# Expert outputs of a mixture-of-experts layer: from a TensorE scatter to indirect transfers that add to a token table

**Profiler page.** One profiled execution on the slowest core, in us unless ns is written; L12 is line 12 of the kernel. 1 busy time (PEld: TensorE's weight loads), 2 busy tenths in 40 slices (PEclk: granted clock), 3 DMA queues, 4 the chain that ended last, 5 costly groups with the idle time before them and its releaser, 6 DMA issues.

```text
span 1487.1 us, 19398 instructions
## 1 busy us (share of the span) xinstructions
PE 1468.0 (99%) x6950; PEld 1218.2 (82%) x6950; DVE 1167.2 (78%) x962; ACT 946.0 (64%) x835; POOL 37.5 (3%) x69
## 2 busy tenths in 40 slices
PE   7999999999999999999999999999999999999998
PEld 5888888888888888888888888888888888888886
DVE  4575555555567688898998899899889889889887
ACT  5455434334535577777777777777777777777774
POOL 2002000000010000000000000000000000000000
PEclk9989999999999999999999999999999999999999
DMA  9727555555521399999989999999999998999994
GB/s 358 219 83 225 181 194 192 179 194 162 194 86 57 115 371 381 365 348 380 369 305 388 377 342 372 377 337 344 380 368 343 379 373 316 374 377 350 377 378 156
DMA packets 193180, 433.78 MB, mean 292 GB/s; under 512 B 7048, under 2 KB 9344, under 8 KB 193008
## 3 DMA queue, kind: packets, MB, share of 16 engines
q1 hardware_dynamic: 191088, 426.40, 79.6%
q0 software_dynamic: 2048, 6.78, 2.1%
HBM read 432.11 MB, written 1.05 MB: 291 GB/s over the span
## 4 chain that ended last, share of the span: by engine, by line
PE 97%; DVE 1%; issue 0%; ACT 0%; DMA 0%; SPq 0%; DVEq 0%
PE bank L375 29%; PE bank L377 29%; PE bank L376 29%; PE bank L1486 2%; PE bank L1371 1%; PE bank L1314 1%; PE bank L1439 1%; DVE wlo L342 1%; PE bank L1248 1%; PE bank L1603 1%; PE bank L1607 0%; PE bank L1407 0%; PE bank L1382 0%; PE bank L1594 0%; PE bank L1593 0%
## 5 line engine op out<-in xcount | busy, mean ns | idle before, releaser
L342 DVE TENSOR_TENSOR wlo<-raw,whi 128x2048 fp32r<-128x2048 f32 (+1 forms) x404 | 921.9, 2285 | 208.5 <-ACT whi L337 208.1
L337 ACT ACTIVATE whi<-raw 128x2048 fp32r<-128x2048 f32 (+1 forms) x404 | 773.4, 1916 | 407.4 <-PE bank L377 397.1
L375 PE MATMUL bank<-whi,xTh 128*128 128x512 f32 (+1 forms) x1360 | 535.1, 393 | 4.7 <-issue 3.4
L377 PE MATMUL bank<-whi,xTl 128*128 128x512 f32 (+1 forms) x1360 | 527.3, 388 | 0.0
L376 PE MATMUL bank<-wlo,xTh 128*128 128x512 f32 (+1 forms) x1360 | 526.6, 387 | 0.0
L375 PEld LDWEIGHTS bank<-whi,xTh 128*128 128x128 f32 x1360 | 255.9, 188 | 59.1 <-issue 4.5
L377 PEld LDWEIGHTS bank<-whi,xTl 128*128 128x128 f32 x1360 | 255.8, 188 | 53.5
L376 PEld LDWEIGHTS bank<-wlo,xTh 128*128 128x128 f32 x1360 | 256.2, 188 | 49.9
L375 PE MATMUL bank<-whi,gTh 128*128 128x512 f32 x544 | 212.6, 391 | 0.0
L377 PE MATMUL bank<-whi,gTl 128*128 128x512 f32 x544 | 211.8, 389 | 0.0
L376 PE MATMUL bank<-wlo,gTh 128*128 128x512 f32 x544 | 211.7, 389 | 0.0
(11 more groups left out here) (211 smaller groups left out, 635.8 us busy)
## 6 DMA issues: line engine op xcount, KB each, us to landing
raw<-in_expert_w SPq DMA_DIRECT2D x336, 1024.0 KB, 6.7
raw<-in_ffn_w SPq DMA_DIRECT2D x42, 1024.0 KB, 5.0
raw<-in_w_in SPq DMA_DIRECT2D x16, 1024.0 KB, 5.3
raw<-in_w_out SPq DMA_DIRECT2D x8, 1024.0 KB, 7.9
big<-in_cmp_w POOLq DMA_DIRECT2D x4, 1024.0 KB, 8.8
ct<-in_consts SPq DMA_DIRECT2D x1, 1370.0 KB, 14.9
raw<-in_w_in SPq DMA_DIRECT2D x2, 560.0 KB, 17.1
x<-in_x SPq DMA_DIRECT2D x1, 1024.0 KB, 5.0
```

What stands on the lines that cost most here:

```text
L337: nc.scalar.activation(u.hi[:, 0:n], u.raw[:, 0:n], ACT.Copy).then_inc(s_hi, 1)
L342: nc.vector.tensor_tensor(u.lo[:, 0:n], u.raw[:, 0:n], u.hi[:, 0:n].bitcast(F32), ALU.subtract).then_inc(s_lo, 1)
L375: nc.tensor.matmul(o, xh, wh, start=start, stop=False)
L377: return nc.tensor.matmul(o, xl, wh, start=False, stop=stop)
```

**Starting point.**

| quantity | value |
|---|---|
| time, median of 3 runs | 1502.79 us (1498.4 to 1503.03) |
| profiled execution, own time | 1488.97 us |
| its span | 1487.1 us |
| TensorE busy | 1468.0 us (99%) |
| VectorE busy | 1167.2 us (78%) |
| ScalarE busy | 946.0 us (64%) |
| GpSimd busy | 37.5 us (3%) |
| chain that ended last, share of TensorE | 97% |
| DMA, 16 engines, mean over the span | 292 GB/s |

**Reference program.**

```python
def swiglu(x, w1, w3, w2):
    return (jax.nn.silu(x @ w1) * (x @ w3)) @ w2

def moe_swiglu(x, router, w1, w3, w2):
    logits = (x @ router).astype(jnp.float32)
    top_v, top_i = lax.top_k(logits, TOP_K)
    top_w = jax.nn.softmax(top_v, axis=-1)
    gate = jnp.sum(jax.nn.one_hot(top_i, N_EXPERTS, dtype=jnp.float32) * top_w[..., None], axis=-2).astype(x.dtype)
    out = jnp.zeros_like(x)
    for e in range(N_EXPERTS):
        out = out + gate[..., e:e + 1] * swiglu(x, w1[e], w3[e], w2[e])
    return out
...
x = x + moe_swiglu(rms_norm(x, ffn_norm_g[1]), router_w[0], expert_w1[0], expert_w3[0], expert_w2[0])
```

**Change tried.** A table in device memory gets a row for each of the 256 tokens and 128 spare rows. GpSimd fills the token rows from `x` once, before the experts. For experts 0 to 6 ScalarE scales the output, slot by slot, with the gate of the token that sits in the slot, from PSUM into `yg` in SBUF, and GpSimd issues one indirect transfer that adds the 128 rows of 4 KB to the table. The row number and gate of every slot come from four small matmuls for each pair of experts (`slot_stats`: one-hot matrix by a matrix with 4 columns) and four small VectorE operations (`slots_of_pair`). An empty slot goes to a spare row. During expert 7 the table is read back into `x`. Expert 7 is scattered by TensorE as before, and so is the second round.

```diff
+        stat = sb("stat", [P, NT, NE, 4], F32R)
+        slots = sb("slots", [P, 2, 4])
+        table = nc.dram_tensor("table", (S + SLOTS, D), F32, kind="Internal").ap()
+        yg = nc.alloc_sbuf_tensor_at("yg", [P, D], F32, offset=big_at + 4 * D)
...
         @block.gpsimd
+            pool.wait_ge(x_mid, 8)
+            pool.dma_start(table[0:S, :].rearrange("(t p) d -> p t d", p=P), x[:]).then_inc(s_table, 16)
+            pool.dma_start(table[S:, :], x[:, 0, :]).then_inc(s_table, 16)
+
+            def send(e, h):
+
+                pool.wait_ge(yg_ready, 2 * e + 2)
+                pool.wait_ge(s_table, 16 * e + 32)
+                pool.indirect_dma_start(out=table, out_offset=bass.IndirectOffsetOnAxis(ap=row[:, h:h + 1], axis=0),
+                                        in_=yg[:, :], in_offset=None, compute_op=ALU.add).then_inc(s_table, 16)
+
+            for e in range(NE - 1):
+                send(e, e % 2)
+            pool.wait_ge(s_table, 16 * (NE - 1) + 32)
+            pool.dma_start(x[:], table[0:S, :].rearrange("(t p) d -> p t d", p=P)).then_inc(s_back, 16)
...
         @block.scalar, blocks (of one expert)
+                if by_table and follows:
+                    act.wait_ge(slots_ready, 2 * g + 2)
+                    act.wait_ge(s_table, 16 * k + 32)
                 for j in range(2):
                     act.wait_ge(used, base + rounds + FFN_UNITS - 1 + j)
+                    if by_table and follows:
+                        nc.scalar.activation(yg[:, j * FB:(j + 1) * FB], bank[6 + j][:, :], ACT.Copy,
+                                             scale=gslot[:, half:half + 1]).then_inc(yg_ready, 1)
+                        continue
                     nc.scalar.copy(ygh[:, 4 * j:4 * j + 4, :],
                                    bank[6 + j][:, :].rearrange("p (c n) -> p c n", c=4)).then_inc(ygh_ready, 1)
...
         @block.vector, gates_and_flag
                 link(tt(gate[:], ra[:], bc(rsc1[:], 2, NE), ALU.mult))
+                for t in range(NT):
+                    V.tensor_copy(stat[:, t, :, 0:2], bc(C("slot")[:, 2 * t:2 * t + 2], 1, NE)).then_inc(stat_ready, 1)
+                link(V.tensor_copy(stat[:, :, :, 2], gate[:]))
+                tt(stat[:, :, :, 3], gate[:], stat[:, :, :, 2].bitcast(F32), ALU.subtract).then_inc(stat_ready, 1)
...
+            def slots_of_pair(g):
+
+                dve.wait_ge(stat_psum, g + 1)
+                dve.wait_ge(s_table, 32 * g + 32)
+                V.tensor_copy(slots[:], bank[1][:, 0:8].rearrange("p (h n) -> p h n", h=2)).then_inc(slots_step, 1)
+                dve.wait_ge(slots_step, 2 * g + 1)
+                V.scalar_tensor_tensor(rowf[:], slots[:, :, 1], C("slot")[:, 4:5], spread(C("slot")[:, 5:6], 1, 2),
+                                       ALU.mult, ALU.add).then_inc(slots_step, 1)
+                dve.wait_ge(slots_step, 2 * g + 2)
+                tt(row[:], rowf[:], slots[:, :, 0], ALU.add).then_inc(slots_ready, 1)
+                tt(gslot[:], slots[:, :, 2], slots[:, :, 3], ALU.add).then_inc(slots_ready, 1)
...
         @block.vector, blocks
                 split_g(kb, 1)
+                if by_table and half == 0:
+                    slots_of_pair(g)
...
+                if by_table and follows:
+                    rest_unit(dve, Unit(base + FFN_UNITS + 3, rounds))
+                    return
+                if by_table:
+                    dve.wait_ge(s_back, 16)
                 split_y(0)
...
         @block.tensor
+            def slot_stats(g, e):
+
+                pe.wait_ge(stat_ready, NT + 1)
+                for h in range(2):
+                    for t in range(NT):
+                        i = T.matmul(bank[1][:, 4 * h:4 * h + 4], onehot[:, t, h * SLOTS:(h + 1) * SLOTS],
+                                     stat[:, t, ds(e + h, 1), :].rearrange("p a n -> p (a n)"), start=(t == 0), stop=(t == NT - 1))
+                i.then_inc(stat_psum, 1)
...
         @block.tensor, blocks
+                if by_table and half == 0:
+                    slot_stats(g, k)
+                    if last_pair:
+                        turn_onehot()
...
-                pe.wait_ge(ohT_ready, g + 1)
-                scatter(k, half)
-                if follows:
-                    up(base + FFN_UNITS, rounds, 1, 1, xgh[1 - half], xgl[1 - half])
-
-                    pe.wait_ge(sc_done, 4 * (k + 1))
-                    if half == 1:
-                        turn_onehot()
+                if not by_table:
+                    pe.wait_ge(ohT_ready, g - NE // 2 + 2)
+                    scatter(k, half)
+                up(base + FFN_UNITS, rounds, 1, 1, xgh[1 - half], xgl[1 - half])
+                if by_table:
+                    pe.wait_ge(yg_ready, 2 * (k + 1))
+                    return
```

More of the change, by code:

```diff
@@ L70, in const_layout @@
                     ("before", P), ("ones", P), ("iota", P), ("cos", NT * 8), ("sin", NT * 8),
-                    ("ccos", 8), ("csin", 8), ("cmask", NT * CP), ("cvalid", NT * CP), ("blk", NH)):
+                    ("ccos", 8), ("csin", 8), ("cmask", NT * CP), ("cvalid", NT * CP), ("blk", NH), ("slot", 6)):
         out[name] = (at, n)
@@ L116, in const_table @@
     put("mhalf", np.full((P, 8), -0.5))
+    one = np.ones(P)
+    put("slot", np.stack([r, one, r + P, one, -(S + r), S + r], 1))
     return c
@@ L234, in build @@
         flag = sb("flag", [P, 1], I32)
+        stat = sb("stat", [P, NT, NE, 4], F32R)
+        slots = sb("slots", [P, 2, 4])
+        rowf = sb("rowf", [P, 2])
+        row = sb("row", [P, 2], I32)
+        gslot = sb("gslot", [P, 2])
+        table = nc.dram_tensor("table", (S + SLOTS, D), F32, kind="Internal").ap()
         xTf = big[:, 0:KC * S].rearrange("p (c s) -> p c s", c=KC)
@@ L300, in build @@
                                                            sem("scattered"), sem("scatter_added"))
+        stat_ready, stat_psum, slots_ready = sem("stat_ready"), sem("slot_stats"), sem("slots_ready")
+        slots_step = sem("slots_step")
+        yg_ready, s_table, s_back = sem("yg_ready"), sem("table_written"), sem("x_read_back")
         dve_order, pool_order = sem("dve_order"), sem("pool_order")
@@ L456, in _ @@
                 experts(MOE2)
-                sp.wait_ge(sc_done, 4 * 2 * NE)
+                sp.wait_ge(sc_done, 4 * (1 + NE))
             for j in range(2):
                 for t in range(NT):
-                    sp.wait_ge(sc_done, 4 * (NE - 1) + 2 * j + t + 1)
+                    sp.wait_ge(sc_done, 2 * j + t + 1)
                     sp.dma_start(out[t * P:(t + 1) * P, j * FB:(j + 1) * FB], x[:, t, j * FB:(j + 1) * FB]).then_inc(s_out, 16)
@@ L729, in copy_onehot, with blocks @@
             def copy_onehot(g):
-                act.wait_ge(ohT_psum, g + 1)
+                act.wait_ge(ohT_psum, g - NE // 2 + 2)
                 nc.scalar.copy(onehotT[:].rearrange("p h s -> p (h s)"), bank[5][:, :]).then_inc(ohT_ready, 1)
-            def blocks(base, rounds, turns, k, g, half, follows):
+            def blocks(base, rounds, turns, k, g, half, follows, by_table, last_pair=False):
                 kb = k * NFB + NT * NFB
@@ L737, in blocks @@
                     step(base + 4, rounds + (f - 1) * 6, turns + (f - 1), kb + f, 1)
-                if half == 0:
+                if half == 0 and (last_pair or not by_table):
                     copy_onehot(g)
@@ L757, in experts @@
             def experts(base, k0):
+                by_table = k0 == 0
                 split_gathered(k0 // 2, True)
@@ L764, in experts @@
                         blocks(base + h * FFN_UNITS, p * (2 * FFN_UNITS), p * (2 * FFN_UNITS // RAW),
-                               k0 + p * 2 + h, k0 // 2 + p, h, True)
+                               k0 + p * 2 + h, k0 // 2 + p, h, True, by_table)
                 for h in range(2):
-                    blocks(base + (NE - 2 + h) * FFN_UNITS, 0, 0, k0 + NE - 2 + h, k0 // 2 + NE // 2 - 1, h, h == 0)
+                    blocks(base + (NE - 2 + h) * FFN_UNITS, 0, 0, k0 + NE - 2 + h, k0 // 2 + NE // 2 - 1, h, h == 0,
+                           by_table, True)
             experts(MOE, 0)
@@ L1156, in split_gathered, with blocks @@
                                                ALU.subtract).then_inc(xgl_ready, 1)
-            def blocks(base, rounds, k, g, half, e, first_slot, follows):
+            def slots_of_pair(g):
[8 more added lines that the diff above has]
+                tt(gslot[:], slots[:, :, 2], slots[:, :, 3], ALU.add).then_inc(slots_ready, 1)
+            def blocks(base, rounds, k, g, half, e, first_slot, follows, by_table):
                 kb = k * NFB + NT * NFB
@@ L1166, in blocks @@
                 split_g(kb, 1)
+                if by_table and half == 0:
+                    slots_of_pair(g)
                 if follows and half == 1:
-                    dve.wait_ge(ohT_psum, g + 1)
+                    if by_table:
+                        dve.wait_ge(stat_psum, g + 1)
+                    else:
```

(54 more changed lines are left out.)

**After the run.** Run time went down by 0.65%.

With 20 runs of each kernel the change takes 1490.67 us (median; 1478.07 to 1493.8) against 1497.66 us before (1489.36 to 1504.53). The ratio is 0.9935 with a 95% interval of 0.9908 to 0.9962. That goes with the means, which are 9.7 us apart (1497.1 and 1487.4 us); the medians are 7.0 us apart.

The account below looks back on a forecast made before the run. TensorE was taken as the limit through the experts, so what leaves its queue leaves the span: 1502.8 - 12.7 - 1.3 + 2.5 + 0.9 = 1492.2 us. Predicted 1492.5 us, range 1487 to 1503.

Parts of the forecast that it names:

- The scatters: In experts 0 to 6, seven scatters of 8 TensorE matmuls, 1.81 us each, leave the chain of waits: 12.7 us removed.
- VectorE's relief: VectorE loses six operations per expert; as it isn't the limit, nothing was counted for it.
- The turns of the one-hot matrix: On TensorE, three of four turns of the one-hot matrix, 0.44 us each, go: 1.3 us removed.
- The 16 matmuls for the slot numbers: On TensorE, 16 matmuls with 4 columns, each between 0.11 and 0.23 us: 2.5 us added.
- VectorE's four small operations ahead of the experts: Between the gates and the rest of a unit TensorE waits for, four operations of 0.2 us: 0.9 us added.
- The sum: Whole kernel: 1502.8 less 12.7 and 1.3, plus 2.5 and 0.9, gives 1492.2 us.
- The base: Whole kernel before the change: 1502.8 us, the time from which the forecast's terms were taken or to which they were added.
- The strongest way to slower: Adds make loads late or VectorE wait for the last add: 3 us lost per expert, 1513 us; slower had 0.13.
- The delay of 3 us: Weight loads beside an add: a delay of 3 us fits, with 12.2 us for landings of 6.5, at most 8.5.
- The other half: VectorE waits for the last add before forming the next pair's row numbers; part of the 3 us lost per expert.

**Why the prediction was right, and which terms of it were off.**

The forecast was 1492.5 us, about 10 us less than before; measured were 1490.67 us and a ratio of 0.9935 (0.9908 to 0.9962), 9.7 us less by the means. The cause is what TensorE no longer does. It was busy matmul after matmul through the experts, and seven scatters of 8 matmuls left its queue. Below, the experts' stretch runs from the first matmul on expert weights to the end, in the profiled execution: 979.4 us before, 966.9 us after.

- **The scatters, 12.7 us removed.** Right, in mechanism and size. With eight matmuls put back in each of the seven places and all else of the change kept, the stretch of the experts rose from 966.9 to 979.7 us, 12.8 us, and the kernel before had 979.4 us. Eight of them took 1.81 us, as a scatter did.
- **VectorE's relief counted as nothing.** Borne out. With its gate-and-add work of seven experts cut to one column in the kernel before, VectorE was busy 14.5 us less, and the experts' stretch was 979.9 us against 979.4. And with the eight matmuls put back, all of the relief was kept (1144.2 us busy, against 1167.2 before) and nothing of the gain was left.
- **The turns of the one-hot matrix, 1.3 us removed.** Four at 0.44 us became one at 0.52 us: 1.2 us.
- **The 16 matmuls for the slot numbers, 2.5 us added.** Too large: this step failed in its size. The forecast put each between 0.11 and 0.23 us. Four take 0.34 us, 1.4 us in all, or 1.8 us with the 0.12 us by which the matmul behind each four comes late. With 4 columns they pass faster than a turn with 128.
- **VectorE's four small operations ahead of the experts, 0.9 us added.** They took 0.47 us. The forecast added up durations of 0.2 us, and four of them are 0.8 us, not 0.9; in the trace neighbours overlap, and all four start within 0.4 us.
- **The sum.** Removed 12.7 and 1.2, added 1.4 to 1.8 inside the stretch: 12.1 to 12.5 us less, where the profiles show 979.4 - 966.9 = 12.5. With 0.5 us ahead of the stretch the change is worth about 12 us, not 10.
- **The base, 1502.8 us.** That the absolute time came so near is in part luck. TensorE spent 10 us or some 25 us at half clock in each of the two mixers ahead of the experts, in either kernel, which moves the time by some 13 us. The base, the median of three runs, lay in the long group by its time; 20 runs of that kernel gave 1497.66 us. Twelve of the 20 runs after the change fell in the long group as well, so the median did too: 1502.8 less the 12 us that the change is worth is 1490.8, and 1490.67 was measured. In the short group the kernel after takes 1478.6 us, which is below the stated range of 1487 to 1503. The forecast had no term for this.
- **The strongest way to slower, late loads or a late add, 1513 us.** It didn't happen, and the reason given holds: a load has 12.2 us to land before it is needed, behind one of the adds the loads landed after 9.6 us, at most 10.7, and ScalarE never waited for one. The delay of 3 us that the forecast allowed an add is the upper end: against the same stretches of the kernel without adds it was 0.5 to 3.2 us. With the seven adds left out the stretch was 967.2 us, no shorter. But the room is small: behind the last add and beside the read back one load took 12.2 us. With three more adds behind each, the median landing in one such stretch was 13.4 us, ScalarE waited for loads for 46.1 us in all, and the stretch of the experts grew by 18.6 us; the kernel took 1.0136 of the time before (1.0090 to 1.0182). The other half, VectorE waiting for the previous add, was missed by some 6 us: the last add took 12.7 us from GpSimd's start, and the slot rows of a next pair are formed 18.4 us after the start of the add before them.

The Trainium skill, "DMA: Bandwidth & Descriptors", Rules for kernel authors, says that an accumulating DMA reads its destination and writes it later. By that rule each add loads the memory twice. The counts of the profile's page show only the second half: HBM written rose by 3.67 MB with the seven adds (2.62 to 6.29 MB), and HBM read was 433.16 MB with them and without them. If the rule holds here, the 378 GB/s that the profile gives from 766 to 810 us, where an add runs, understates what is asked of the memory. That the adds delay loads by 0.5 to 3.2 us is measured; how much of it is the read isn't.

**What to carry to other kernels.**

Where the chain of waits ran through one engine matmul by matmul, work taken out of its queue came back one for one (12.8 us for 12.7), and relief of an engine beside it came back as nothing. Count the spacing in the queue (0.227 us here), not the 0.39 us that a row of the profile gives for one such matmul. Before traffic is moved onto DMA engines that already look full, compare the time from issue to landing with the time that the ring of buffers leaves, and leave room: one 0.5 MB add per expert was free, four in a row cost 0.9 us for each extra one. Take the gain of a change from the stage that it touches, at like clock, when a stage beside it varies by more than the gain.

**What the runs showed of the hardware.**

- TensorE's granted clock fell from 1.00 to 0.50 once in each mixer of every profile here. In the 10 us before it fell TensorE ran short matmuls, mostly of 32 to 256 columns, with no idle time in its rows. The clock came back after 10 to 14 us in two profiles (the kernel before, and the change with its matmuls put back) and after some 24 to 27 us in the other four, in code that is the same in all six. Within one kernel the times fall in two groups with it: 1490.95 and 1504.4 us for the kernel before. Why it takes long or short isn't shown.
- Full-size matmuls (128x512) start 0.227 us apart at full clock. The Trainium skill, "TensorE: Matmul & The Clock Gate", Back-to-back issue gap, has N / 2.4 + 2.5 ns for an isolated matmul of N columns, 216 ns at 512, and 131 ns for a sustained stream of weight loads and matmuls. These traces, with a weight load to each matmul, are 11 ns above the first and do not agree with the second.
- The DMA share hardly tells whether there is room. From 766 to 810 us it was 1.02 with one add, where every load landed in time, and 1.04 with four, where ScalarE waited for loads; away from the adds, from 830 to 880 us, it was 1.03 at 393 GB/s. The time from issue to landing told them apart.
